# A streaming encoder layer on eight cores: bias in four loads, first token block in two, two groups of VectorE work moved

## The edit

The bias is read in four loads of two heads each, every one issued once the one before has landed; the first stays in the old place, the other three stand between weight tiles 6 and 7. The first token block is loaded, scaled, split and multiplied in two pieces of 672 and 384 tokens, the second pair's first weights are loaded ahead of the second block, and one warming matmul fewer is issued. The four `xog` products of slot 12 move to slot 11, and the scale and reciprocal of `own_scale` move from slot 5 to slot 3.

```diff
--- before.py
+++ after.py
@@ -58,6 +58,8 @@
 WHOLE_GATES = [12, 13, 14, 15]
 UNSPLIT = [T_GATE[g] for g in WHOLE_GATES] + list(range(T_OUT, T_GU))
 K_PIECES = [(0, 2), (2, 4), (4, 8)]
+
+X_CUT = NEAR + 384
 X1_PIECES = [(0, 1), (1, 2), (2, 4), (4, 6), (6, 8)]
 W_PLACES = 8
 AHEAD = 8
@@ -65,7 +67,7 @@
 
 LOOP = [4] * 8 + [3] * 3
 
-ARRIVAL = ["k00", "x0", "x1", "k10", "k01", "k11", "x2", "x3", "k02", "k12", "x4", "x5", "x6", "x7"]
+ARRIVAL = ["k00", "x0", "k10", "x1", "k01", "k11", "x2", "x3", "k02", "k12", "x4", "x5", "x6", "x7"]
 
 
 
@@ -303,7 +305,7 @@
 
 
         gain_loaded, const_loaded, own_loaded, rel_loaded = sem("gain_loaded"), sem("const_loaded"), sem("own_loaded"), sem("rel_loaded")
-        x_loaded = [sem(f"x_loaded{n}") for n in range(KT)]
+        x_loaded, x0_loaded = [sem(f"x_loaded{n}") for n in range(KT)], sem("x0_loaded")
         k_loaded = [[sem(f"k_loaded{p}{j}") for j in range(3)] for p in range(2)]
         kva_loaded = [sem("ka_loaded"), sem("va_loaded")]
         w_loaded = [sem(f"w_loaded{n}") for n in range(RAW_PLACES)]
@@ -486,6 +488,10 @@
                 sp.dma_start(w_raw[n][:, :, :], w_stream[W_SPLIT + i]).then_inc(w_loaded[n], 16)
 
             def load_x(k):
+                if k == 0:
+                    sp.dma_start(x_raw[:, 0, 0:X_CUT], x_list[0][:, 0:X_CUT]).then_inc(x_loaded[0], 16)
+                    sp.dma_start(x_raw[:, 0, X_CUT:], x_list[0][:, X_CUT:]).then_inc(x0_loaded, 16)
+                    return
                 sp.dma_start(x_raw[:, k, :], x_list[k]).then_inc(x_loaded[k], 16)
 
             def load_k(p, j):
@@ -518,13 +524,22 @@
             sp.wait_ge(rel_stored, 64)
             row = rel_dram[0:1, 0:1]
 
-            skewed = bass.AP(tensor=row.tensor, offset=row.offset, ap=[[1, P], [RELW, H_A], [1, 2 * P]])
-            sp.dma_start(bias[:, :, :], skewed).then_inc(bias_loaded, 16)
+            def load_bias(g):
+
+
+                need(sp, bias_loaded, 16 * g)
+                skewed = bass.AP(tensor=row.tensor, offset=row.offset + 2 * g * RELW, ap=[[1, P], [RELW, 2], [1, 2 * P]])
+                sp.dma_start(bias[:, 2 * g:2 * g + 2, :], skewed).then_inc(bias_loaded, 16)
+
+            load_bias(0)
             by_row = bass.AP(tensor=row.tensor, offset=row.offset + REL, ap=[[RELW, H_A], [SKEYS, DQ], [1, SKEYS]])
             sp.dma_start(s_bias[:, :], by_row).then_inc(s_bias_loaded, 16)
             sp.dma_start(cka[:, :], cache_ka).then_inc(cache_a_loaded, 16)
-            for i in (8, 6, 7):
-                load_w(i)
+            load_w(8)
+            load_w(6)
+            for g in range(1, 4):
+                load_bias(g)
+            load_w(7)
             sp.wait_ge(kva_scaled, 2)
             sp.dma_start(ka_out, ka_near[:, :]).then_inc(near_stored, 16)
             sp.dma_start(va_out, va_near[:, :]).then_inc(near_stored, 16)
@@ -579,6 +594,11 @@
 
             def x_first(k):
                 act.wait_ge(x_loaded[k], 16)
+                if k == 0:
+                    act.activation(x_hi[:, 0, 0:X_CUT], x_raw[:, 0, 0:X_CUT], ACT.Copy, scale=gain[:, 0, 0:1]).then_inc(xhi_done, 1)
+                    act.wait_ge(x0_loaded, 16)
+                    act.activation(x_hi[:, 0, X_CUT:], x_raw[:, 0, X_CUT:], ACT.Copy, scale=gain[:, 0, 0:1]).then_inc(xhi_done, 1)
+                    return
                 act.activation(x_hi[:, k, :], x_raw[:, k, :], ACT.Copy, scale=gain[:, 0, k:k + 1]).then_inc(xhi_done, 1)
 
             def square(k):
@@ -711,7 +731,7 @@
             unit_out("V", 1)
             unit_out("S", 0)
             split_hi(8)
-            act.wait_ge(bias_loaded, 16)
+            act.wait_ge(bias_loaded, 64)
             act.activation(bias[:, :, P:], bias[:, :, P:], ACT.Identity, bias=prev_neg).then_inc(bias_ready, 1)
             split_hi(9)
             q_first(qa_hi[:, :, :], range(0, 4), 0)
@@ -887,20 +907,25 @@
                 for _ in range(count):
                     pe.matmul(to[:, 0:width], ones[:, 0:P], wide, start=True, stop=True)
 
-            def early_first(p, k):
+            def chunks(k, piece):
+
+
+                return list(enumerate(CHUNKS)) if k else list(enumerate(CHUNKS))[2 * piece:2 + piece]
+
+            def early_first(p, k, piece=0):
 
                 j = next(j for j, (a, b) in enumerate(K_PIECES) if a <= k < b)
-                pe.wait_ge(xhi_done, k + 1)
+                pe.wait_ge(xhi_done, k + 2 if k else piece + 1)
                 pe.wait_ge(kw_lo, 2 * j + p + 1)
                 for m, w in enumerate((w_hi, w_lo)):
-                    for c, (at_, width) in enumerate(CHUNKS):
+                    for c, (at_, width) in chunks(k, piece):
                         pe.matmul(k_bank(p, c)[:, 0:width], w[:, p, k, :], x_hi[:, k, at_:at_ + width],
                                   start=(k == 0 and m == 0), stop=False)
 
-            def early_rest(p, k):
-
-                pe.wait_ge(xlo_done, k + 1)
-                for c, (at_, width) in enumerate(CHUNKS):
+            def early_rest(p, k, piece=0):
+
+                pe.wait_ge(xlo_done, k + 2 if k else piece + 1)
+                for c, (at_, width) in chunks(k, piece):
                     last = pe.matmul(k_bank(p, c)[:, 0:width], w_hi[:, p, k, :], x_lo[:, k, at_:at_ + width],
                                      start=False, stop=(k == KT - 1))
                     if k == KT - 1:
@@ -913,11 +938,13 @@
                 for p in range(2):
                     early_rest(p, k)
 
-            keep_busy(bank[3][:, 0, :], 6, 512)
-            for p in range(2):
-                for k in range(2):
-                    early_first(p, k)
-                    early_rest(p, k)
+            keep_busy(bank[3][:, 0, :], 5, 512)
+            for piece in range(2):
+                for p in range(2):
+                    early_first(p, 0, piece)
+                for p in range(2):
+                    early_rest(p, 0, piece)
+            early_keys(1)
             for k in range(2, 5):
                 early_keys(k)
             pe.wait_ge(rel_loaded, 32)
@@ -1355,7 +1382,13 @@
                 dve.tensor_tensor(w_lo[:, p, a:b, :], w_raw[p][:, a:b, :], w_hi[:, p, a:b, :].bitcast(F32), ALU.subtract).then_inc(kw_lo, 1)
 
             def x_rest(k):
-                dve.wait_ge(xhi_done, k + 1)
+                if k == 0:
+                    for n, cols in enumerate((slice(0, X_CUT), slice(X_CUT, LIST))):
+                        dve.wait_ge(xhi_done, n + 1)
+                        dve.scalar_tensor_tensor(x_lo[:, 0, cols], x_raw[:, 0, cols], gain[:, 0, 0:1], x_hi[:, 0, cols].bitcast(F32),
+                                                 ALU.mult, ALU.subtract).then_inc(xlo_done, 1)
+                    return
+                dve.wait_ge(xhi_done, k + 2)
                 dve.scalar_tensor_tensor(x_lo[:, k, :], x_raw[:, k, :], gain[:, 0, k:k + 1], x_hi[:, k, :].bitcast(F32),
                                          ALU.mult, ALU.subtract).then_inc(xlo_done, 1)
 
@@ -1409,7 +1442,7 @@
             def x_norm(k):
 
                 dve.wait_ge(x_loaded[k], 16)
-                dve.wait_ge(xlo_done, KT)
+                dve.wait_ge(xlo_done, KT + 1)
                 dve.tensor_tensor(x_raw[:, k, :], x_raw[:, k, :], rstd_bc[:, :], ALU.mult).then_inc(x_normed, 1)
 
             def x_rest_half(k):
@@ -1593,16 +1626,16 @@
                 for _ in range(splits):
                     split_lo(w_next)
                     w_next = next_split(w_next)
-                if n in (12, 13):
+                if n in (11, 13):
                     dve.wait_ge(pv_done, ITEMS.index(("Bs", 0)) + 1)
-                    for j in range(4 * (n - 12), 4 * (n - 12) + 4):
+                    for j in range(2 * (n - 11), 2 * (n - 11) + 4):
                         dve.scalar_tensor_tensor(xog[:, j, :], own[:, j, :], gain[:, 2, j:j + 1], own_scale[:, :],
                                                  ALU.mult, ALU.mult).then_inc(xog_ready, 1)
                 if n == 9:
                     dve.wait_ge(qz_ready, 4)
                     dve.wait_ge(q_lo_done, 3)
                     dve.tensor_tensor(h_own[:, :, :], xn[:, 0, :, :], xn[:, 1, :, :], ALU.add).then_inc(own_whole, 1)
-                if n == 5:
+                if n == 3:
                     dve.tensor_scalar(own_scale[:, :], own_scale[:, :], 1.0, X_LIFT, ALU.min, ALU.mult).then_inc(own_scaled, 1)
                     dve.wait_ge(own_scaled, 1)
                     dve.reciprocal(own_back[:, :], own_scale[:, :]).then_inc(own_scaled, 1)
```

## The computation

```python
def swa_prompt(q, k, v, sink, table):
    ...
    logits = jnp.einsum('bcqkgd,bcskd->bckgqs', qc, kband).astype(jnp.float32) * SCALE
    logits = logits + rel_bias_block(table, CHUNK, BAND, pad)
    ...
    probs = sink_softmax(logits, sink)
def sb_attend(q, k, v, q_pos0):
    ...
    log_w = z + lax.cumsum(log_fail, axis=3, reverse=True)
    w = jnp.exp(jnp.where(vis, log_w, NEG))
...
    qa, ka, va, qb, kb, vb, ga, gb = mixer_inputs(rms_norm(xp, norm_mix_pre[l]), w_in[l])
    oa = swa_prompt(qa, ka, va, attn_sink[l], rel_bias)
    ob = sb_prompt(qb, kb, vb)
    mix = merge(oa, ob, ga, gb, w_branch_a[l], w_branch_b[l], w_out[l])
    xp = xp + rms_norm(mix, norm_mix_post[l])
    xp = xp + rms_norm(swiglu(rms_norm(xp, norm_ffn_pre[l]), w_gate_up[l], w_down[l]), norm_ffn_post[l])
```

## Where the time went without the edit

| | before |
|---|---|
| time, median of 3 runs | 321.65 us (321.59 to 322.03) |
| profiled execution | 321.71 us, its span on the slowest core 319.1 us |
| TensorE (PE) busy | 306.5 us (96%) |
| weight loads of TensorE (PEld) | 273.7 us (86%) |
| VectorE (DVE) busy | 261.6 us (82%) |
| ScalarE (ACT) busy | 213.4 us (67%) |
| one split, VectorE / ScalarE | 1218 ns / 1051 ns, 100 each |
| DMA | 70.59 MB, 221 GB/s over the span |
| shares of the chain that ended last | PE 65%, DVE 22%, ACT 5% |

### Its profile

How to read it: one execution, slowest core, us unless ns; L and a number is a source line. 1 busy time by engine, 2 the same in 40 slices (tenths; PEclk the granted TensorE clock), 3 DMA queues, 4 the chain that set the end, 5 groups by cost and what they waited for, 6 DMA issues and landing times.

```text
span 318.9 us, 8740 instructions; the slowest of 8 cores (317.7 to 319.1 us)
## 1 busy us (share of the span) xinstructions
PE 306.5 (96%) x3733; PEld 273.7 (86%) x3733; DVE 261.6 (82%) x373; ACT 213.4 (67%) x349; POOL 7.4 (2%) x17
## 2 busy tenths in 40 slices
PE   8899999999999999999999989999999999999991
PEld 3798987889886776888899879998999999999991
DVE  1699899859765756799996998978799999989954
ACT  2899655287653564978757959333888888789911
POOL 0000000001110110000000000000000000000000
PEclk9999999999999999999999999999999999999997
DMA  6996568876510224794999599599999999999101
GB/s 140 286 331 226 156 190 63 129 249 216 186 66 6 66 100 144 248 291 141 291 328 330 227 266 329 201 272 313 325 298 334 315 356 329 343 301 325 65 2 68
DMA packets 22013, 70.59 MB, mean 221 GB/s; under 512 B 2776, under 2 KB 5400, under 8 KB 21976
## 3 DMA queue, kind: packets, MB, share of 16 engines
q1 hardware_dynamic: 21976, 70.05, 71.4%
HBM read 68.26 MB, written 1.79 MB: 220 GB/s over the span
## 4 chain that ended last, share of the span: by engine, by line
PE 65%; DVE 22%; ACT 5%; issue 4%; DMA 2%; SPq 0%; ACTq 0%
DVE w L1343 11%; PE bank L1010 10%; PE bank L989 7%; PE bank L1074 7%; PE bank L1065 7%; PE bank L1013 5%; PE bank L1285 5%; PE bank L897 4%; PE bank L904 2%; DMA x_raw<-in_x_list 2%; DVE fail L1526 2%; PE bank L968 2%; PE bank L1182 2%; ACT w L570 2%; PE bank L1227 2%
## 5 line engine op out<-in xcount | busy, mean ns | idle before, releaser
L1343 DVE SCALAR_TENSOR_TENSOR w<-w_raw,w 128x1024 f16<-128x1024 f32 x100 | 118.7, 1218 | 10.7 <-ACT w L570 10.7
L570 ACT ACTIVATE w<-w_raw 128x1024 f16<-128x1024 f32 x100 | 100.8, 1051 | 1.9 <-DMA w_raw<-in_w_stream 1.5
L1010 PE MATMUL bank<-xn,w 128*128 128x132 f16 x960 | 65.0, 220 | 0.0
L1010 PEld LDWEIGHTS bank<-xn,w 128*128 128x128 f16 x960 | 57.5, 97 | 1.8 <-issue 0.7
L1013 PE MATMUL bank<-xn,w 128*128 128x132 f16 x480 | 37.7, 220 | 0.0
L1013 PEld LDWEIGHTS bank<-xn,w 128*128 128x128 f16 x480 | 30.2, 97 | 0.0
L1010 PE MATMUL bank<-act,w 128*128 128x132 f16 x352 | 23.8, 220 | 0.0
L1526 DVE TENSOR_TENSOR_SCAN fail<-fail 128x512 f32<-128x512 f32 x16 | 19.2, 1240 | 4.8 <-ACT fail L751 4.8
L989 PE MATMUL bank<-w,x 128*128 128x256 f16 x192 | 22.6, 273 | 0.0
L1074 PE MATMUL bank<-x,w 128*128 128x384 f16 (+1 forms) x144 | 22.5, 313 | 0.0
L1065 PE MATMUL bank<-w,x 128*128 128x256 f16 x192 | 21.8, 273 | 0.0
(11 more groups left out here) (229 smaller groups left out, 499.4 us busy)
## 6 DMA issues: line engine op xcount, KB each, us to landing
w_raw<-in_w_stream SPq DMA_DIRECT2D x114, 512.0 KB, 8.8
x_raw<-in_x_list SPq DMA_DIRECT2D x8, 528.0 KB, 10.2
bias<-rel_scratch SPq DMA_DIRECT2D x1, 1024.0 KB, 19.1
out_kb<-k_near SPq DMA_DIRECT2D x1, 576.0 KB, 3.8
own<-in_x_own SPq DMA_DIRECT2D x1, 528.0 KB, 4.6
w_raw<-in_w_stream SPq DMA_DIRECT2D x4, 128.0 KB, 8.1
w_raw<-in_w_stream SPq DMA_DIRECT2D x2, 256.0 KB, 10.0
ckb<-in_cache_kb SPq DMA_DIRECT2D x1, 512.0 KB, 5.4
```

The lines of the kernel that those rows point to most:

```text
L570: act.activation(w16[:, w_place(i), 0, :, :], w_raw[raw_place(i)][:, :, :], ACT.Copy, scale=W_LIFT).then_inc(w_hi_done, 1)
L1010: pe.matmul(acc_of(s), w16[:, place, 0, s, :], x[:, m, k_of(s), :], start=first_of(s) and m == 0, stop=False)
L1343: dve.scalar_tensor_tensor(w16[:, w_place(i), 1, :, :], w_raw[raw_place(i)][:, :, :], W_LIFT, w16[:, w_place(i), 0, :, :], ALU.mult, ALU.s ...
```

## On the chip

New time over old: 1.0242, so slower.

The changed kernel takes 329.98 us (median of 6 runs) against 321.84 us for the kernel before on the same chip. The ratio is 1.0242, with a 95% interval of 1.0202 to 1.0282: slower by about 7.8 us (0.0242 x 321.84). One of the six runs took 353.57 us, with a lower granted clock on the cores of one die; the ratio is that of the other runs.

The account below looks back on a forecast made before the run. The kernel was taken as a chain on TensorE (96% busy). From 321.65 us, plus 10.5 stop and 1 clock, minus 0.6 first block and 1.6 VectorE waits, it reached 331.0 us, range 326.5 to 334.5.

Parts of the forecast that it names:

- the bias holds the queue, so tile 7 lands at 82 to 84 us: DMA queue works in order; three bias quarters ahead of weight tile 7 make it land at about 82 to 84 us.
- ScalarE blocks, so TensorE stops after the first query unit: ScalarE's split of tile 7 precedes an eviction the second query unit needs; 8.5 to 11.5 us lost, 10.5 taken.
- an even 6.8 us per quarter: Each bias quarter costs about 4.3 us of queue plus some 2.5 us of latency, near 6.8 us.
- The clock: TensorE's clock may fall in the stop after the first query unit: up to 2 us more, 1 taken.
- the first block in two pieces gives 0.6 us: First real matmul starts about 1 us earlier, of which ScalarE and VectorE pass on about 0.6 us.
- 1.6 us from the moved VectorE work: The reciprocal's wait of 0.50 us and the scan's 1.03 plus 0.1 go, 1.6 us together.
- The prediction's way to a faster kernel: A bias quarter lands in about 3 us, tile 7 arrives in time, only gains remain: 319.5 us; faster given 0.12.

## Looking back

### Why the prediction was right, and where it missed

The forecast was 331.0 us, 9.4 us above the kernel before; measured were 329.98 us, a ratio of 1.0242 or about 7.8 us. **The main cause is where three quarters of the bias load stand in the one DMA order.** Added alone to the kernel before, the four bias loads gave a ratio of 1.0238; with everything else of the change kept and the bias in one load in its old place again, it was 0.9974, and with four loads back to back in that place 0.997. So what costs is neither the four loads nor the rest of the change, but that three of them stand ahead of weight tile 7.

- **The step "the bias holds the queue, so tile 7 lands at 82 to 84 us" held in kind, with its times somewhat off.** It was read from two rows: 1 MB of bias landing 20.1 us after its issue, and a 64 KB load behind it needing 19.4. On the changed kernel's slowest core tile 7 was issued at 72.7 us, not near 76, and landed at 81.0; on the seven others ScalarE could split it at 74.8 to 79.4 us. The Trainium skill, page "DMA: Bandwidth & Descriptors", section "Queues, rings and completion order", says that each DMA engine consumes its descriptors in ring order; this case agrees: with the waits between the quarters taken out, tile 7 was issued at 64.9 us and still landed at 80.3 us, behind them.
- **The step "ScalarE blocks, so TensorE stops after the first query unit" held.** ScalarE waited 9.37 us for tile 7 with an eviction behind it, and TensorE 8.08 us for that eviction. The size was too large: 10.5 us taken, 8.1 measured on the slowest core and 3.3 to 6.8 on the seven others. The prediction read one core and an even 6.8 us per quarter; the three moved quarters landed 3.3 to 7.1 us after their issue, on the slowest core 5.7, 4.3 and 6.5.
- **The clock: 1 us taken, 2.0 measured.** On the slowest core the stop of 8.1 us had become a delay of 10.1 us by the first attention item. The granted clock fell from 2.4 to 1.2 GHz in the stop and was back between 86 and 88 us, some 4 to 5 us after TensorE resumed. The Trainium skill, page "TensorE: Matmul & The Clock Gate", section "HAM oscillation — how this bites in real kernels", describes waits for DMA after which the matmuls start at the low clock; the stretches here show it: 16 matmuls took 1.94 us behind the stop and 1.08 once the clock was back.
- **The step "the first block in two pieces gives 0.6 us" failed.** The first real matmul did start earlier, by 1.0 us as the median of the cores; on core 6 at 6.94 us against 8.60. But there TensorE then waited 1.58 us for the second pair's weights: in the new order both pairs are multiplied with the first piece, and those weights land only behind the whole first block, are split by ScalarE at 8.68 us and by VectorE at 9.13. The second block, now behind those weights in the order, was scaled from 11.47 us instead of 8.65. As a median of the cores the next projection started no earlier (36.15 us against 36.0), and its latest core was later (37.8 against 36.4). The two cores without a wait for these weights, 1 and 5, started it 0.7 us earlier than before. In the three kernels measured with the old first block the latest core started it at 36.4 to 37.2 us, in the five with the new one at 37.3 to 38.2. In time, the moved VectorE work alone gave 0.9949 and the same with the new first block 0.9974; the difference, about 0.8 us lost, is not resolved, as the intervals overlap (0.9933 to 0.9966 and 0.9951 to 0.9998), so its sign rests on the traces.
- **The step "1.6 us from the moved VectorE work" held.** Alone it won 1.65 us (0.9949, interval 0.9933 to 0.9966), and TensorE's waits of 0.50, 0.17 and 1.03 us are gone.
- **The prediction's way to a faster kernel, that the slow rate belongs to the one large load and a quarter lands in about 3 us, did not come.** The shortest took 3.3 us, but most took 4 to 7. Loads that follow each other are as slow in quarters as in one: with the DMA engines mostly busy (share 0.7 to 1.1) the rows moved at 64 GB/s in the one load of the kernel before, at 45 to 74 in four loads back to back in the old place, and at 66 to 94 in the three quarters without waits. Four back to back in the old place took about 20 us together.
- **The total was close in part by luck.** On the slowest core the stop was 2.4 us shorter than taken, while the clock cost 1.0 us more and the first block gave nothing for its 0.6 us, and these errors partly cancel.
- What was not foreseen either: putting tile 7 ahead of the quarters saves only a part (ratio 1.0152). On the slowest core the stop moves to the sixth query unit, 5.6 us long, because tile 9 stands behind the quarters as well and lands after 84 us.

Left open: why 1 KB rows of the skewed read move at under a quarter of the tiles' rate. No run changed their size, their alignment or the number of cores that read at once.

### What to carry to other kernels

Before a load is moved in a single DMA order, price it by the time it holds the engines, not by its bytes: issued without waits, 768 KB of bias rows held them for about 10 us, and what was issued behind them came late: tile 7 near 80 us, or tile 9 after 84 where tile 7 went first. The slow load belongs where the next loads have slack, as in the old place, when SyncE had no other tile to issue for some 15 us. Cutting it into pieces changed nothing measurable where the pieces stood together there, and costs much if they are put ahead of a tile that an engine with fixed order needs before it may evict.

When work is put in smaller pieces to start sooner, look at the second operand: on the slowest core the first matmul began 1.7 us earlier, and TensorE then waited 1.6 us for weights that had been second in line.

### What the runs showed of the hardware that was not expected

- The same loads land at quite different times on the eight cores. In the changed kernel ScalarE could split tile 7 at 74.8 us on core 5 and at 81.1 us on core 6, and the spans went from 319.4 to 327.6 us. Before, with the slow load out of the way, they lay within 1.4 us.
- A stop of 3.3 us on core 1 left the granted clock at 1.00 throughout; a stop of 3.4 us on core 5 was followed by 0.50 between 76 and 80 us. With the waits between the quarters taken out, a stop of 2.3 us on core 7 was followed by 0.50 as well, so the length of the stop alone did not decide it. That the spans of cores 1 and 5, 319.4 and 321.9 us, differ for this reason is likely and not shown. The two stretches of the changed kernel (columns: total, busy time of PE, PEld, DVE, ACT and POOL, granted clock, DMA share, GB/s), core 5 first, then core 1:

```profile
76.00:80.00 4.00, 3.69 (x34) 3.70 (x35) 1.98 (x3) 3.44 (x5) 1.04 (x2) 0.50 0.99 290
```

```profile
76.00:80.00 4.00, 3.51 (x61) 3.51 (x62) 3.13 (x5) 3.63 (x6) 1.04 (x2) 1.00 0.99 288
```

In the same 4 us core 5 got through 34 matmuls and core 1 through 61.
